# Second router: first half's rows turned ahead into seven banks, gate rows moved, first products behind two of four gathered groups

## What was changed

Three things change, all at the second experts' stage except the second, whose tile order holds for both layers.

- Turning: tiles 0 to 6 of the first half of rows are turned into seven banks (0, 1, 2, 3, 5, 6, 7) as soon as that half is normalised; then the second half, with tile 7 in bank 0 at the end. The logits' products stay four tiles behind.
- First products: a gathered group now holds tiles (0, 2), (1, 3), (4, 6), (5, 7) instead of (0, 4), (1, 5), (2, 6), (3, 7), and TensorE waits for two evicted groups ahead of the first gate product and for the other two ahead of the third weight piece, instead of for all four ahead of the first.
- The fourth gate's rows (`gate_rows(3)`) are made behind the affinities' turn instead of ahead of the logits' turn.

```diff
--- before.py
+++ after.py
@@ -664,8 +664,12 @@
 
     def turned_in(u, k):
 
-        return (0, 1, 2, 3, 5, 6, 7, 0)[k] if u >= 5 else k % 4
-
+        return (0, 1, 2, 3, 5, 6, 7, 0)[k] if u >= 5 or u == norm_of_moe[1] else k % 4
+
+
+    def first_ks(n):
+
+        return n % 2 + 4 * (n // 2), n % 2 + 4 * (n // 2) + 2
 
     behind = {("ff", 0): ("mi", 0), ("mi", 0): ("ff", 1), ("ff", 1): ("ff", 2), ("ff", 2): ("mi", 1), ("mi", 1): ("ff", 3)}
 
@@ -940,6 +944,8 @@
             gate_rows(m, banks)
 
         def last_gate():
+            yield
+            yield
             gate_rows(3, [6, 7])
             yield
 
@@ -962,6 +968,19 @@
                 T.wait_ge(*(E.hT_whole if u in norm_of_mix else E.hT_dve).at(u, 0))
                 turn(KT - 1, 0)
                 turn(KT - 1, 1).then_inc(*E.hT_pe.inc(u, KT - 1))
+                return
+            if u == norm_of_moe[1]:
+                T.wait_ge(*E.gate_part.at(3))
+                for k in range(KT - 1):
+                    if k in (2, 3):
+                        T.wait_ge(*E.x_new.at(u - 1, "half" if k == 2 else 1))
+                    turn(k, 0)
+                for k in range(KT):
+                    if k == KT - 1:
+                        T.wait_ge(*E.hT_dve.at(u, 0))
+                        turn(k, 0)
+                    turn(k, 1).then_inc(*E.hT_pe.inc(u, k))
+                    after(k)
                 return
             for k in range(KT):
                 if k == 4 and between:
@@ -1160,7 +1179,7 @@
             T.wait_ge(*E.rt_dve.at(layer, "sel0"))
             for n in range(4):
                 for j in range(2):
-                    i = gather(psum[:, 2 + n, j * P:(j + 1) * P], n + 4 * j, slice(0, P))
+                    i = gather(psum[:, 2 + n, j * P:(j + 1) * P], first_ks(n)[j], slice(0, P))
                 i.then_inc(*E.rt_pe.inc(layer, ("first", n)))
 
             def other_rows():
@@ -1190,6 +1209,9 @@
 
             def matrix(g, mat, lhs, banks):
                 for kp in range(KT // 2):
+                    if g == 0 and mat == "gate" and kp % 2 == 0:
+                        T.wait_ge(*E.rt_dve.at(layer, ("first", kp)))
+                        T.wait_ge(*E.rt_act.at(layer, ("first", kp + 1)))
                     slots = [got["moe", layer, g, mat, kp, j] for j in range(GRP)]
                     if (g, mat, kp) == LAST_KP:
                         for kk in range(2):
@@ -1221,9 +1243,6 @@
             for g in range(N_GRP):
                 if g:
                     T.wait_ge(*E.moe_dve.at(layer, g - 1, ("back", 3)))
-                else:
-                    T.wait_ge(*E.rt_act.at(layer, ("first", 3)))
-                    T.wait_ge(*E.rt_dve.at(layer, ("first", 2)))
                 matrix(g, "gate", m.xg[:, g], (0, 1))
                 if g == 0:
                     other_rows()
@@ -1876,7 +1895,7 @@
             for k in range(1, KT, 2):
                 C.wait_ge(*E.hT_pe.at(u, k))
                 C.wait_ge(*E.gained.at(u))
-                af(hT[:, k, :], psum[:, k % 4, 0:S], ACT.Identity, scale=gain_col[:, k:k + 1],
+                af(hT[:, k, :], psum[:, turned_in(u, k), 0:S], ACT.Identity, scale=gain_col[:, k:k + 1],
                    bias=mods[1][:, k:k + 1]).then_inc(*act.ev(E.hT_act, u, k))
             C.preload_act_table(ACT.Exp)
             C.wait_ge(*E.rt_dve.at(layer, "max"))
@@ -1885,7 +1904,7 @@
                 run(ahead)
             for n in (1, 3):
                 C.wait_ge(*E.rt_pe.at(layer, ("first", n)))
-                for j, k in enumerate((n, n + 4)):
+                for j, k in enumerate(first_ks(n)):
                     i = af(m.xg[:, 0, k, :], psum[:, 2 + n, j * P:(j + 1) * P], ACT.Identity, scale=gain_col[:, k:k + 1],
                            bias=mods[1][:, k:k + 1])
                 i.then_inc(*act.ev(E.rt_act, layer, ("first", n)))
@@ -2456,7 +2475,7 @@
             gain(u, layer, "ffn_norm_g", mods[1], (2 * layer + 1, 0))
             for k in range(0, KT, 2):
                 V.wait_ge(*E.hT_pe.at(u, k))
-                ts(hT[:, k, :], psum[:, k % 4, 0:S], gain_col[:, k:k + 1], mods[1][:, k:k + 1], ALU.mult, ALU.add).then_inc(
+                ts(hT[:, k, :], psum[:, turned_in(u, k), 0:S], gain_col[:, k:k + 1], mods[1][:, k:k + 1], ALU.mult, ALU.add).then_inc(
                     *dve.ev(E.hT_dve, u, k))
 
             V.memset(m.work2[E16, :], 0.0)
```

## The program it belongs to

```python
def ec_moe(h, router_w, router_b, w_gate, w_up, w_down):
    B, S, _ = h.shape
    cap = CAPACITY_FACTOR * S // N_EXPERTS
    logits = jnp.einsum("bsd,de->bse", h, router_w, preferred_element_type=F32) + router_b.astype(F32)
    aff = jax.nn.softmax(logits, axis=-1)
    gate, idx = lax.top_k(jnp.swapaxes(aff, 1, 2), cap)
    bidx = jnp.arange(B)[:, None, None]
    xg = h[bidx, idx]
    hid = jax.nn.silu(jnp.einsum("becd,edf->becf", xg, w_gate)) * jnp.einsum("becd,edf->becf", xg, w_up)
    y = jnp.einsum("becf,efd->becd", hid, w_down) * gate[..., None].astype(h.dtype)
    return jnp.zeros_like(h).at[bidx, idx].add(y)
...
    for l in range(DEPTH):
...
        x = x + gate * y                                      # mixer's rows
        shift, scale, gate = adaln(cond, ada_w[l, 1], ada_b[l, 1])
        h = rms_norm(x, ffn_norm_g[l]) * (1 + scale) + shift
        x = x + gate * ec_moe(h, router_w[l], router_b[l], moe_w_gate[l], moe_w_up[l], moe_w_down[l])
```

## Baseline

| what | before |
|---|---|
| median of 3 runs (range) | 2703.87 us (2702.73 to 2706.56) |
| profiled execution, its own time | 2706.46 us |
| span of its trace | 2705.2 us |
| PE busy | 2298.7 us (85%) |
| DVE busy | 1087.7 us (40%) |
| ACT busy | 805.9 us (30%) |
| mean DMA rate | 261 GB/s |
| chain that ended last | PE 63%, DMA 27%, DVE 5%, ACT 3% |

### One profiled run, no edit

How to read it: one execution, slowest core, us unless ns; L and a number is a source line. 1 busy time by engine, 2 the same in 40 slices (tenths; PEclk the granted TensorE clock), 3 DMA queues, 4 the chain that set the end, 5 groups by cost and what they waited for, 6 DMA issues and landing times.

```text
span 2705.2 us, 28728 instructions
## 1 busy us (share of the span) xinstructions
PE 2298.7 (85%) x12062; PEld 1395.7 (52%) x12062; DVE 1087.7 (40%) x1748; ACT 805.9 (30%) x1178; POOL 1.2 (0%) x5
## 2 busy tenths in 40 slices
PE   7987666667877667666999999999999999999999
PEld 4632111113552111112888644678888885447887
DVE  2331000103651000103765543667667554446774
ACT  3321000002430000002444432544454344235543
POOL 0000000000000000000000000000000000000000
PEclk8999888888989888888999999999999999999999
DMA  9799999999649999999756432356566573225662
GB/s 380 300 369 421 421 422 421 421 422 371 247 156 414 421 421 421 421 421 360 200 189 169 163 108 91 124 146 191 191 174 187 187 197 115 94 78 151 173 191 78
DMA packets 329905, 705.23 MB, mean 261 GB/s; under 512 B 15889, under 2 KB 227089, under 8 KB 277552
## 3 DMA queue, kind: packets, MB, share of 16 engines
q1 hardware_dynamic: 329776, 703.40, 71.0%
HBM read 702.30 MB, written 1.05 MB: 260 GB/s over the span
## 4 chain that ended last, share of the span: by engine, by line
PE 63%; DMA 27%; DVE 5%; ACT 3%; issue 1%; SPq 1%; DVEq 0%; ACTq 0%
PE psum L870 60%; DMA ring<-in_moe_w_up 12%; DMA ring<-in_moe_w_down 6%; DMA ring<-in_moe_w_gate 5%; PE psum L874 3%; DVE arena L2232 1%; DMA arena<-in_moe_w_gate 1%; DMA arena<-in_moe_w_down 1%; DMA arena<-in_moe_w_up 1%; DMA ring<-in_ada_w 1%; ACT ring L1699 1%; DVE lent_r L2232 1%; SPq L712 1%; ACT xn L1699 1%; DVE ring L2232 1%
## 5 line engine op out<-in xcount | busy, mean ns | idle before, releaser
L870 PE MATMUL psum<-ring,arena 128*32 128x512 f32 (+2 forms) x3208 | 607.1, 666 | 243.8 <-DMA ring<-in_moe_w_up 86.0
L870 PE MATMUL psum<-lent_r 128*128 128x512 f32 (+1 forms) x3344 | 610.9, 345 | 3.0 <-DVE lent_r L2232 2.9
L870 PEld LDWEIGHTS psum<-lent_r 128*128 128x128 f32 x3344 | 524.6, 189 | 89.4 <-issue 6.9
L870 PEld LDWEIGHTS psum<-ring,arena 128*32 128x32 f32 (+2 forms) x3208 | 153.5, 128 | 670.1 <-issue 217.4
L2232 DVE TENSOR_TENSOR lent_r<-ring,lent_r 128x2048 fp32r<-128x2048 f32 (+1 forms) x158 | 347.0, 2197 | 206.2 <-ACT lent_r L1699 206.2
L1699 ACT ACTIVATE lent_r<-ring 128x2048 fp32r<-128x2048 f32 (+1 forms) x158 | 290.2, 1842 | 293.0 <-PE psum L870 216.6
L1699 ACT ACTIVATE arena<-psum 128x512 f32<-128x512 f32 (+2 forms) x103 | 55.5, 575 | 826.4 <-PE psum L870 781.3
L870 PE MATMUL psum<-ring,hT 128*128 128x512 f32 x512 | 243.0, 607 | 8.5 <-ACT ring L1699 5.5
L870 PE MATMUL psum<-lent_r,arena_r 128*128 128x512 f32 x1056 | 242.4, 391 | 0.0
L870 PE MATMUL psum<-arena 128*32 128x512 f32 (+6 forms) x648 | 196.4, 497 | 33.4 <-DMA arena<-in_moe_w_up 7.8
L2232 DVE TENSOR_TENSOR arena<-psum,arena 128x512 f32<-128x512 f32 (+2 forms) x21 | 20.3, 978 | 506.1 <-PE psum L870 506.1
(11 more groups left out here) (182 smaller groups left out, 1632.8 us busy)
## 6 DMA issues: line engine op xcount, KB each, us to landing
ring<-in_moe_w_up SPq DMA_DIRECT2D x120, 1024.0 KB, 26.7
ring<-in_moe_w_gate SPq DMA_DIRECT2D x119, 1024.0 KB, 26.7
ring<-in_moe_w_down SPq DMA_DIRECT2D x112, 1024.0 KB, 27.0
ring<-in_ffn_wi SPq DMA_DIRECT2D x176, 512.0 KB, 5.1
ring<-in_w_in SPq DMA_DIRECT2D x46, 1024.0 KB, 5.2
ring<-in_ffn_wo SPq DMA_DIRECT2D x44, 1024.0 KB, 4.9
ring<-in_ada_w SPq DMA_DIRECT2D x43, 1024.0 KB, 10.2
arena<-in_moe_w_gate SPq DMA_DIRECT2D x9, 1024.0 KB, 26.3
```

The costliest lines, as they stand in the source:

```text
L870: return T.matmul(out, lhsT, rhs, start=start, stop=stop, **kw)
```

## Expected

The experts' stream, restarted by the second layer's first gate product, was taken to set the pace, so earlier products end the program equally earlier: 1.25 + 0.5 + 1.35 + 0.8 = 3.9 us less, 2700.0 us, range 2697.2 to 2703.2.

## On the chip

About level: a run takes 0.16% less time than it did.

| | before | after |
|---|---|---|
| median (range), 20 runs each | 2704.14 us (2700.70 to 2708.04) | 2700.08 us (2690.33 to 2705.74) |
| ratio, 95% interval | | 0.9984 [0.9977, 0.9991] |
| profiled execution / its span | 2706.46 / 2705.2 us | 2703.0 / 2701.7 us |

A forecast was written before the change was run, and what follows sets the result against it.

The forecast's parts named there:

- the DMA engines at 0 GB/s while the whole router works: Second router: weight slots full, DMA engines at 0 GB/s; the stream restarts when the first gate product frees a slot.
- Turns moved into the pause: TensorE's 1.18 us idle before the second half's turns: six turns of 0.24 us moved there, 1.25 us less net.
- a clock that rises sooner: Second router: steady TensorE work from 780 us may raise the granted clock sooner, up to 1 us, counted as 0.5.
- Gate rows behind the affinities' turn: Second router: gate rows (1.98 us) moved from ahead of the logits' turn into VectorE's selection, 1.35 us less.
- First products behind two groups: First gate product: it needn't wait for the last ScalarE evictions of 0.81 us, 0.8 us less.
- The gathers' work stays the same: Gathers ahead of the first gate product: their work and the bytes stay the same, so no term in the sum.
- its way to the other side: Gathers wholly at the low clock: two microseconds lost there and behind, time 2703 or 2704 us; slower given 0.04.

## Afterwards

### Why the prediction was right, and where its terms were off

**The main cause.** The program got 4 us faster because the chain of small steps ahead of the second layer's first gate product got about 4.3 us shorter, while the weight stream stood still and waited for that product. All 15 weight slots are full, and from about 793.5 us before (796.8 after) to 812 us the DMA engines move nothing. The first new load is issued 3.65 us behind the start of the first gate product and the first up piece 4.02 us behind it, and from there the experts' stream takes a fixed time. In the traces of seven kernels (before, after, and five with one thing changed) that time was 445.2 to 445.5 us, with the first gate product at anything from 805.7 to 815.6 us. So each microsecond taken from the chain of turns, logits, selection and gathers is taken from the program. Shown by delay: nine unread matmuls ahead of that product moved it by 7.9 us, and the stream's end with it, and the program took 0.37% more [0.23%, 0.51%]; the same matmuls a little later, where loads are in flight, left the stream at 445.4 us and cost 0.08% [0.00%, 0.17%]. One reading was too wide: the prediction had the DMA engines at 0 GB/s while the whole router works, but during the turns and the logits' products they still load at 426 to 429 GB/s. It changes nothing in the sum, as only the restart counts. The Trainium skill, page "DMA: Bandwidth & Descriptors", section "Anatomy of one DMA — SWDGE (gpsimd) path", states that DMA engines wait on no semaphore and that such waits stand on the issuing sequencer; the trace agrees: the queue that issues the loads has the wait on TensorE, 31.0 us at the longest before and 28.2 us after.

**The total.** Forecast was 3.9 us less, 2700.0 us; measured were 4.06 us less, 2700.08 us, interval 2.4 to 6.2 us. The part-by-part account from the traces, the gathers left out, is 2.1 + 1.35 - 0.1 + 0.97 = 4.3 us. From the first turn to the first gate product the whole change took 24.56 us; two kernels with the old code up to there, with gathers about as slow as its own (6.79 and 6.75 us), took 28.90 and 29.05 us, 4.3 to 4.5 us more. That the medians meet the forecast within 0.1 us is luck: the interval is 3.8 us wide, and the forecast's terms were each off by up to 0.4 us.

**Turns moved into the pause: mechanism right, size too small.** The prediction counted 1.25 us for six turns moved into the pause ahead of the second half and 0.5 us for a clock that rises sooner. With the turning changed alone, first turn to logits' copy took 8.10 us, with the whole change 8.00 us, against 10.11 to 10.25 us in the five traces with the old order: 2.1 us. By the rows, 1.4 us of it is the turns moved and 0.75 to 0.85 us the clock's. The turns were undersized because all six were priced at 0.24 us; two of them stood between router products, where a turn took 0.31. The clock was undersized because it rose over 3 us sooner behind the first turn: the granted clock read 1.00 from the ninth microsecond (0.90 in the eighth) in the kernel before, where TensorE had paused 1.18 us ahead of the second half, and from the fifth with the change, where the pause is filled. Before, two router products ran at 1.04 us before they fell to 0.79; with the turning changed alone one ran at 1.01 and the next at 0.60 us. The Trainium skill, page "TensorE: Matmul & The Clock Gate", Part 1, says that the slow clock is the state of rest and that activity releases it; these rows agree.

**Gate rows behind the affinities' turn: right to the digit.** Forecast was 1.35 us for making the fourth gate's rows later, inside VectorE's selection; with that move alone, and with the whole change, copy to logits' turn fell from 1.81 to 0.46 us. In the whole change 0.11 us came back, from the logits' turn to the gathers (9.34 to 9.45 us): there the affinities' turn took 0.60 us instead of 0.39. The gate rows took 3.36 us in their new place instead of 1.98, but TensorE still idled 2.66 us behind them before the selection was done, so that cost nothing.

**First products behind two groups: 0.97 instead of 0.8 us.** The prediction took off the length of the last ScalarE evictions, 0.8 us; the whole wait for them was 0.9 us in all five traces that keep it, and none in the two where the first product waits for two of the four gathered groups only. By the traces it counts in the second layer only: in the first layer the DMA engines run at 421 to 423 GB/s all through the router, so nothing there waits for this release. The three parts were timed alone too. They moved the time by 0.01 to 0.03% each, with intervals of 0.09% to either side; together that is 0.06%, 1.6 us, less than the 4.06 us of the whole change but within such noise. For the parts only the traces are evidence, not the measured times.

**"The gathers' work stays the same": true of the work, not of one pair of traces.** The 32 gathers took 5.19 us in the profiled execution before and 6.72 us in the one after, which hides 1.53 of the 4.3 us and leaves 2.9. Such a difference comes without the change: two kernels that are the same as the one before up to this point took 6.75 and 6.79 us, and all seven traces lie between 5.19 and 6.79 us. The granted clock from 800 to 810 us was 0.58 and 1.00 where they took 5.19 us, and 0.55 and 0.77 where they took 6.72 us. In stretches of half a microsecond, the clock left 0.50 about 2.9 us into the block where it took 5.19 us, 4.1 where it took 5.80, 5.0 where it took 6.22, and 6.1 to 6.3 where it took 6.72 to 6.79. The prediction named gathers wholly at the low clock as its way to the other side. Nearly so they came in the profiled execution after, but they came as well in two of the three traces that are the kernel before up to this point. Whether the change makes slow gathers more frequent, one trace of it can't tell.

**The two spans.** The spans of the two profiled executions differ by 3.5 us, near the gain of the medians, but by accident: the one with the change reached the router 3.4 us later, gained 2.9 us in it, and ran 3.6 us shorter behind the stream in code that wasn't touched. In seven traces the start of the stage varied from 778.4 to 783.3 us and the rest behind the stream from 1444.6 to 1448.2 us.

What stays open: how the change moves the clock's rise in the gathers on average, and why the kernel with nine unread matmuls ahead of the first up product, where TensorE has time to spare, had a median 2.3 us above the one before; its interval reaches to zero.

### What to carry to other kernels

Where a weight stream with a bounded number of slots stands still behind a chain of small steps, shorten that chain: here every microsecond counted in full, while 8 us of TensorE's work where loads were in flight cost the stream nothing. Look at the DMA rate at the end of the chain first: the same edit took 0.97 us off the path where it reads 0 GB/s, and where it reads over 420 there was nothing for it to bring forward. Judge gains of a microsecond by stretches cut at the same events in several traces, never by two spans: the untouched stretch behind the stream differed by up to 3.6 us and the start of the stage by up to 4.9 us between traces, as much as the gain.

### What was not expected of the hardware

Filling a pause of TensorE with six small turns gave back more than was moved, since its granted clock rose sooner too: 2.1 us, of which 1.4 us is the work moved. And one unchanged block of 32 gathers took 5.19 to 6.79 us from one execution to another, by where in it the clock rose; the Trainium skill, page "TensorE: Matmul & The Clock Gate", Part 1, states that one kernel's number of matmuls at the slow clock, and their duration, differ between runs too.
